# A two-layer hybrid trunk step with expert retrieval: moving two modulation products, two pause points and eight row-dot events

### Which function is being tuned?

```python
def peer_ffn(h, lp):
    xt = h.reshape(n_tok, d)
    q = (xt @ lp["peer_wq"]).reshape(n_tok, PEER_HEADS, 2, PEER_HALF)
    s = jnp.einsum("thmd,mhnd->thmn", q, lp["peer_keys"]).astype(jnp.float32)
    v1, i1 = lax.top_k(s[:, :, 0], PEER_TOPK)
    v2, i2 = lax.top_k(s[:, :, 1], PEER_TOPK)
    cand_s = v1[..., :, None] + v2[..., None, :]          # 16 x 16 candidates of a head
    top_s, pos = lax.top_k(cand_s, PEER_TOPK)
    idx = jnp.take_along_axis(cand_i, pos, axis=-1)
    g = jax.nn.softmax(top_s, axis=-1)
    def block(args):                                       # 128 tokens
        act = jnp.einsum("td,thkd->thk", xb, u_tab[ib])
        return jnp.einsum("thk,thkd->td", jax.nn.gelu(act) * gb, v_tab[ib])

def adaln(cond, mod_w, mod_b):                             # the modulation vectors of a layer
    m = jax.nn.silu(cond) @ mod_w + mod_b
    return jnp.split(m, N_MOD, axis=-1)
```

### What was edited?

Four things move; no arithmetic is added or taken away.

- In step 0 the modulation product (1, 9) goes behind the key scores instead of ahead of them, (1, 6) goes right behind (1, 9), ahead of the transposes of step 1, and (1, 7) goes between the q projections of step 1's two tiles. Before, (1, 6) and (1, 7) stood together ahead of both q projections.
- The last pause of the query projection is behind block 15 instead of block 13, on TensorE and ScalarE.
- The dots `u31` go from the third such pause to the fourth.
- The first eight `u` events of a latent step's own retrieval, which all stood at the pause behind the choice of the second tile, are spread over that choice. By the weights of the pauses two of them fall on the first pause of the choice, one each on five later pauses, and the last on the pause behind the choice. The stream of gathers takes the same order: eight first-table rows now stand ahead of the last eight second-table rows of the step before.

```diff
 MOD_AT = {"cum": [(0, 4), (0, 5)], "summed": [(0, 8), (0, 9)], ...
-          "keys": [(1, 9)], "turned": [(1, 6), (1, 7)]}
+          "keys": [(1, 9), (1, 6)], ("in", 0): [(1, 7)]}
...
-MOD_LATE = mod_at("keys", "turned")
+MOD_LATE = mod_at("keys", ("in", 0))
...
-WQ_POINTS = (3, 7, 11, 13)
...
                 if k:
                     turn_h(st, 0, behind)
+                pe.wait_ge(*taken("hT1", k, T - 1, 1))
                 if st.early:
-                    modulation(MOD_AT["turned"])
-                pe.wait_ge(*taken("hT1", k, T - 1, 1))
-                project(st, "q", CHUNK, only=behind)
+                    project(st, "q", CHUNK, only=0)
+                    modulation(MOD_AT["in", 0])
+                    project(st, "q", CHUNK, only=1)
+                else:
+                    project(st, "q", CHUNK, only=behind)
                 yield ("in", 0)
...
-                    if b in WQ_POINTS:
-                        yield ("wq", WQ_POINTS.index(b))
-                modulate_at(st, "keys")
+                    if b % 4 == 3:
+                        yield ("wq", b // 4)
                 pe.wait_ge(*taken("pq", k, 15))
                 pe.wait_ge(*after("keys_in", k))
                 for t in range(T):
                     for i in range(0 if t else len(st.scores_at), 4):
                         key_scores(t, i)
+                modulate_at(st, "keys")
...
-    ("wq", 2): "u30 u31", ("wq", 3): "g1 v15", ...
+    ("wq", 2): "u30", ("wq", 3): "u31 g1 v15", ...
...
             left = events_two(steps[k])
-            plan["exp", 1] = plan["exp", 1] + left[:EARLY]
+            spread(plan, part(("ps", 1), ("exp", 1)), left[:EARLY])
             left = left[EARLY:]
```

### Where does the old version spend its time?

How to read it: one execution, slowest core, us unless ns; L and a number is a source line. 1 busy time by engine, 2 the same in 40 slices (tenths; PEclk the granted TensorE clock), 3 DMA queues, 4 the chain that set the end, 5 groups by cost and what they waited for, 6 DMA issues and landing times.

```text
span 2502.4 us, 20644 instructions
## 1 busy us (share of the span) xinstructions
PE 1411.8 (56%) x6676; PEld 608.0 (24%) x6676; DVE 1545.0 (62%) x4131; ACT 272.8 (11%) x667; POOL 1462.4 (58%) x1540
## 2 busy tenths in 40 slices
PE   6899667896242544365457686888600333332354
PEld 2455432382011211023212263357000000000000
DVE  0349975687986556556482687487899555456501
ACT  1321131210000110010000022211000000000000
POOL 0004527556576567766666646654767777777772
PEclk8889877997666756667667787889655555665687
DMA  9988999999799999999999999988999999999997
GB/s 375 409 337 347 392 361 387 388 397 384 305 414 411 412 410 409 410 411 412 412 410 370 380 412 345 398 344 319 391 355 409 409 409 409 409 409 410 409 410 305
DMA packets 238045, 969.43 MB, mean 387 GB/s; under 512 B 26314, under 2 KB 28746, under 8 KB 227954
## 3 DMA queue, kind: packets, MB, share of 16 engines
q0 software_dynamic: 221184, 805.40, 81.7%
q1 hardware_dynamic: 16754, 162.71, 15.8%
HBM read 964.87 MB, written 3.15 MB: 387 GB/s over the span
## 4 chain that ended last, share of the span: by engine, by line
DMA 36%; PE 24%; DVE 20%; POOL 12%; issue 6%; ACT 2%; SPq 0%; DVEq 0%; ACTq 0%; POOLq 0%
DMA ring<-peer_v_in,vidx 15%; DMA work<-peer_v_in,vidx 10%; POOL ring L646 6%; DVE ring L1796 6%; PE psum L976 6%; PE acc L1022 5%; POOL work L646 4%; DMA work<-peer_u_in,idx 4%; DMA wring<-peer_v_in,vidx 4%; PE psum L952 3%; PE psum L736 2%; DMA ring<-peer_u_in,idx 2%; DVE work L1796 2%; POOL wring L646 2%; PE psum L746 2%
## 5 line engine op out<-in xcount | busy, mean ns | idle before, releaser
L646 POOL DMA_INDIRECT ring<-peer_u_in,idx x496 | 470.5, 949 | 520.2 <-DVE idx L1489 206.2
L1796 DVE CUSTOM_DVE_ANT_0 ring<-ring,h_kept 128x1024 f32<-128x1024 f32 x496 | 585.9, 1219 | 230.4 <-DMA ring<-peer_u_in,idx 223.3
L646 POOL DMA_INDIRECT ring<-peer_v_in,vidx x478 | 457.2, 957 | 254.8 <-issue 116.7
L1022 PE MATMUL acc<-ring,vw 128*32 128x512 f32 x1760 | 332.2, 829 | 339.2 <-DMA ring<-peer_v_in,vidx 312.5
L1796 DVE CUSTOM_DVE_ANT_0 work<-work,h_kept 128x1024 f32<-128x1024 f32 x208 | 249.7, 1220 | 175.5 <-DMA work<-peer_u_in,idx 169.8
L1022 PE MATMUL acc<-work,vw 128*32 128x512 f32 x672 | 149.6, 924 | 323.7 <-DMA work<-peer_v_in,vidx 312.2
L646 POOL DMA_INDIRECT work<-peer_v_in,vidx x226 | 216.0, 956 | 100.5 <-issue 57.2
L646 POOL DMA_INDIRECT work<-peer_u_in,idx x208 | 195.1, 938 | 74.8 <-issue 54.6
L1022 PEld LDWEIGHTS acc<-ring,vw 128*32 128x32 f32 x1760 | 49.9, 126 | 577.1 <-issue 573.4
L736 PE MATMUL psum<-wring,work 128*128 128x512 f32 (+1 forms) x432 | 174.5, 562 | 14.6 <-ACT work L1095 7.4
L976 PE MATMUL psum<-work,wring 128*128 128x256 f32 (+1 forms) x896 | 168.1, 352 | 2.7 <-ACT work L1064 2.7
(11 more groups left out here) (226 smaller groups left out, 1686.1 us busy)
## 6 DMA issues: line engine op xcount, KB each, us to landing
wring<-w_in_in SPq DMA_DIRECT2D x17, 2048.0 KB, 10.5
wring<-peer_wq_in SPq DMA_DIRECT2D x14, 2048.0 KB, 10.4
wring<-mod_w_in SPq DMA_DIRECT2D x10, 2048.0 KB, 13.1
ring<-mod_w_in SPq DMA_DIRECT2D x9, 2048.0 KB, 10.6
wring<-w_out_in SPq DMA_DIRECT2D x8, 2048.0 KB, 10.4
work<-mod_w_in SPq DMA_DIRECT2D x5, 2048.0 KB, 14.2
ring<-peer_u_in,idx POOLq DMA_INDIRECT x496, 11.0
ring<-peer_v_in,vidx POOLq DMA_INDIRECT x478, 8.8
```

Of the source, the lines that this page charges most:

```text
L646: nc.gpsimd.indirect_dma_start(slots[slot_of[n]], None, table, bass.IndirectOffsetOnAxis(ap=at[:, col + r:col + r + 1], axis=0))\
L1022: ins = mm(acc[half][lane:lane + QUAD, :], w[:, at:at + QUAD], two[j - pair][0][:, half * CHUNK:(half + 1) * CHUNK], start=(r == 0), stop= ...
L1796: V.tensor_tensor_reduce(held, held, h_kept[:, :], 1.0, 0.0, ALU.mult, ALU.add, dots[:, dots_at(k, t) + r:dots_at(k, t) + r + 1]).then_inc ...
```

### What were the times without the change?

| what | value |
|---|---|
| time of the profiled execution, its span | 2504.35 us, 2502.4 us |
| busy: TensorE matmul, VectorE, GpSimd, ScalarE | 56%, 62%, 58%, 11% |
| mean DMA rate | 387 GB/s, in the last quarter about 410 GB/s |
| chain of waits, shares: DMA, PE, DVE, POOL | 36%, 24%, 20%, 12% |
| one dot of a first-table row on VectorE | 1.22 us, the next starts 1.14 us later |
| one gather issue on GpSimd | 0.94 us, the next starts 1.24 us later |
| a first-table row from issue to landing (median) | 11.0 us |
| one modulation product (16 matmuls) at the end of step 0 | 1.92 us |

### What was predicted before the run?

It took VectorE and the gather stream together as the bound, GpSimd running ahead only as far as the ring has free places. Sum: 2504.35 + 8 (step 0) + 1.5 (steps 1 and 3), about 2513 us, range 2492 to 2531.

### Did it help?

Change in run time: +1.3%.

The changed kernel takes 2537.44 us (median of four runs, 2534.78 to 2541.13) against 2504.48 us beside it: ratio 1.0129, 95% interval 1.0107 to 1.015. It is slower by some 33 us. A second comparison, beside new runs of the kernel before, gave 1.0087 (1.006 to 1.0114), so the size is known only to about a third of itself; the direction is not in doubt. The profiled execution has a span of 2538.4 us.

A forecast was written before the change was run, and what follows sets the result against it.

The forecast's parts named there:

- the term that was put at 1.5 us: Second tile's choice, steps 1 and 3: rows issued about two behind and one ahead; together 1 to 2 us lost.
- The step 0 term: End of step 0: GpSimd waits some 9 us for product (1, 7) before filling ring place 4; 8 us lost.
- VectorE's wait at the first spread dot: Step 1's choice: VectorE reaches spread dots at 631.8 us, before their rows land, and stalls some 12 us.
- The later pause and the dots `u31`: Query projection's pauses: same work shifts by a few us under the same ring limit; counted as 0.
- The strongest way to the other side: Choice in steps 1 and 3: filled GpSimd holes gained in full, 26.6 us less 8; 2486 us; faster 0.20.

### Why was the prediction right in its direction and too small in its size?

**The direction.** The prediction said slower, 2513 us (its terms add up to 2513.85) with 2492 to 2531 us as the range; the kernel took 2537.4 us, slower, and beyond the range by 6 us. The direction came out right in part by luck: 8 of the 9.5 us that were forecast stood on a wait at the end of step 0, whose share of the final time no run here shows, and the loss came from the term that was put at 1.5 us.

**The main cause.** The eight spread events (dots of first-table rows, moved from behind a latent step's second choice of experts into it) cost most of the loss: alone, on the kernel before, they gave a ratio of 1.0099 (1.008 to 1.0118), 25 us. They put 28 dots, 32 us at 1.14 us each, and a wait of 9.6 us for the first row into that choice, which ended at 721 us instead of 668 us in step 1 (11 us of it are older delay). GpSimd issues the rows in one fixed order, and the 33rd first-table row goes to a place in the choice's own scratch, so that GpSimd waits there for the choice's last instruction. In the kernel before, this wait cost nothing: the dots came behind the choice, so the places of the ring, the ten buffers in which rows land, ran out first, and by the time the 33rd row's turn came, at 701.7 us in step 1, the choice had been over since 668 us. With the dots inside the choice the ring drains, GpSimd reaches the 33rd row early, and stands for 15.6 us in step 1 and 27.6 us in step 3, with the DMA engines down to 3 and 0 GB/s. Behind the choice of step 3 the transfers run at about 410 GB/s nearly to the end, so what was not fetched in the hole was added at the end: the gathers run 33.9 us late right behind it and 33.8 us late at the last row.

Letting GpSimd issue 6 more rows in step 1 and 14 more in step 3 into ring places ahead of that wait, as many as dots had freed, brought the changed kernel from a ratio of 1.0087 (1.006 to 1.0114) to 1.0022 (1.0009 to 1.0034) on the same chip, 17.6 us of the medians.

**The step that failed.** The prediction counted the rows issued by the end of the choice and found about 2 lost in step 1 and about 1 gained in step 3, 1 to 2 us in all. It does not write the count out; ring places alone give it (28 dots done and 10 or 18 places: 38 and 46 rows). In truth 32 rows were out in both steps. The count of places was right: in a run that put the wait for the end of the choice 16 rows further down the stream, GpSimd stopped for dots after 38 and 46 rows. What was missing was the next condition in the stream, the wait for the end of the choice, which stands in GpSimd's code and which the trace of the kernel before shows nowhere as a wait of any size (0.7 us in all). The term was put at 1.5 us and measured 8.7 and 14.9 us in the lag of the gathers (how much later than in the kernel before the same row is issued), 25 us as a run of its own.

The Trainium skill says (TensorE: Matmul & The Clock Gate, section Step-by-step: what each phase is for) that TensorE is the only engine that reorders. The trace agrees for GpSimd: in its 27.6 us of standing it issued none of the rows behind the 33rd, whatever place they go to, while 12 dots ran and freed places one after the other.

**The step 0 term.** The modulation product (1, 7) went behind the first tile's q projection. The prediction gave 9 us of GpSimd's waiting for it ahead of the ring's fifth place, and 8 us lost. GpSimd waited 9.35 us, VectorE lost 7.7 us in three waits for rows, and the convolution's projection of step 1 began 9.6 us later; the stream was 8.3 us late at 458 us. With the product put back ahead of the q projections the lag did not grow there, but by the 193rd row it was 9.1 us, against 9.3 us in the changed kernel. At the end of the kernel its share can't be read: that run's ratio was 1.0092 (1.0073 to 1.0111), and the changed kernel's own 1.0129 (1.0107 to 1.015) in one comparison and 1.0087 (1.006 to 1.0114) in another, so by these ratios between nothing and 9 us of it survives.

**VectorE's wait at the first spread dot.** Forecast 12 us; measured 9.6 us in step 1 and 9.2 us in step 3.

**The later pause and the dots `u31`.** Counted as 0; alone, on the kernel before, they gave 0.999 (0.9977 to 1.0003).

**The strongest way to the other side** was that GpSimd's holes of 16.0 and 10.6 us during the choice are filled by the spread and gained in full. They were not: the dots only changed places with the choice on VectorE, which is busy in both orders, as the prediction said. Nor were they filled for good, as both the prediction and this rival have it: in place of 16.0 us there were waits of 9.9 and 15.6 us in step 1, and 27.6 us in place of 10.6 us in step 3. With 6 and 14 more rows ahead of the wait for the choice, waits for dots remained (8.5 and 8.9 us, 8.0 us), and the kernel stayed at 1.0022 of the kernel before.

### What carries over to other kernels?

When a change removes the wait that an in-order engine stands in, look in its code for the next one behind it: a wait that the trace shows as zero may only be hidden by the one in front. Count how far each engine gets under every condition of its stream (free places, data, and the release of shared scratch), not only under the one that binds now. The Trainium skill (Perfetto Trace Analysis, section Optimization Strategy) advises to look at a gap for the semaphore that is waited on and at the source for the data flow; here the trace of the kernel before gave the first wait with its 16.0 and 10.6 us, and only the source the second.

### What was not expected?

While VectorE works through the two 128x2048 products of the choice, GpSimd's issues of a row take longer: in step 3 of the kernel before, the issues that begin at 1820.1 and 1823.3 us, beside the products from 1819.9 us on, took 2.88 and 1.90 us instead of 0.94 us, and at the four other places with such products two issues each took 2.16 to 2.88 and 1.90 us. And the changed kernel's ratio differed between two comparisons by more than the half-width of either interval (1.0129 and 1.0087), which sets the limit to what single terms of a few us can be told by times here. The growth of the gathers' lag over one stretch repeats better: in two traces of the changed kernel it was 8.3 and 7.9 us between issues 240 and 312, and 14.9 and 13.8 us between issues 1008 and 1080.
